# One projection and state-space kernel on eight cores: a new order of units and jobs, tables in the weights' queue, and matmuls on zeros and constants

## The chip, the cores and the metric

The kernel runs on the 8 cores of one Trainium2 chip. Each core takes 64 of the 512 tokens and needs nothing from the others. The metric is device time in microseconds (us) of the slowest core, from the first to the last instruction and what lies around them. Most runs of a kernel agree within 0.3%.

## What is computed

```python
h = rms_norm(x, norm_pre_g)                       # x: 512 tokens x 2048
b_gate, c_gate, v, z_conv, u, z_ssm = split(h @ w_in)      # 6 x 1024 columns
y_conv = b_gate * causal_dwconv(c_gate * v, conv_w, conv_b) * silu(z_conv)
# s5_branch(u): 64 groups, 64 complex states each, 16 inputs
s_t = lam * s_(t-1) + Bbar u_t;   y = gelu(Re(C s_t) + D u_t)
y_ssm = y * sigmoid(y @ w_glu + b_glu) * silu(z_ssm)
out = x + rms_norm(concat(y_conv, y_ssm) @ w_out, norm_post_g)
...
```

All of it is float32.

## The kernel before, in words

Everything hangs on a stream of 136 units of weights, 512 KB each (`weights[i]`, `load` at L374 to L377), which every core reads from memory in full. SP issues them in order, and with them, at places that `X_AT` names, eight pairs of tiles of x (`xs`, 512 KB each). A buffer is free again when PE has counted up `units_done`; there are `RING` = 9 buffers, and `MORE` = 11 that lie in the memory of `hx` (x times gain, split in two parts) and come free only as the last quarter of u is computed.

PE takes the units in the same order (L1189 to L1193). Of them 80 are the chunks c, v, b, zc, zs of the input projection, of this core's 64 tokens (16 units each, c and v with two halo tokens), 32 are the output projection (16 of `mix_top`, then 16 of `mix_low`), 8 are `g` (the GLU matrix) and 16 are `u`. A u unit (L1046 to L1048) covers all 512 tokens for a quarter of the columns, in three products of the rounded part and the remainder, in four steps; it needs `w_hi` from ACT (L561, `HI` = 3 buffers) and `w_lo` from DVE (L806). `U_AT` and `G_AT` say at which places in the stream these stand.

Between the units PE does jobs, each after a given step of the stream (`_JOBS`; a chunk unit counts one step, a u unit four). The jobs turn tokens into channels (`turn`), pick the halo, transpose tables of powers of lambda that POOL has made (`lam`, L1163, waits for `tables_ready`), contract the prior tokens with them (`v`, L1175), make `bu` (L1101) and the output `y` (L1184). u comes in four quarters, so `lam`, `v`, `bu`, `y` stand four times each. PE, ACT and DVE each run through an order that is written out by hand (`_JOBS`, `ACT_ORDER`, `DVE_ORDER`); every engine works strictly in its own order, so one wait holds all behind it. POOL first makes the constants of the recurrence, and then, from L482 on, one table for each quarter; L512 is the copy that counts up `tables_ready`.

Steps that matter below: job `bT` (L1140) transposes B after ACT's `pad` (L654); `sums` and `rows` carry the norms of the tokens; `q` 0 to 3 on DVE (L743 to L770) turn C into its discretised form, with `c_mixed` counted at L770; ACT's `cpad` (L664) waits for that, and behind it in ACT's order stand `chunk` 0 (L591, L596), which takes the c chunk out of PSUM, and so the jobs `halo` 0 (L1151) and `turn` c (L1146) on PE. At the end the squares of the output row are summed (L679, L1197), a root is taken (L719), and the result is scaled and stored.

## Time and profile before

| | us |
|---|---|
| median of 3 runs | 295.88 (295.38 to 296.12) |
| profiled execution | 294.93 |
| span of its slowest core, 3 | 293.1 |
| spans of the others | 285.9 to 292.2 |
| PE busy in that span | 258.2 (88%) |
| POOL, DVE, ACT busy | 152.5, 162.0, 85.9 |
| weights' DMA queue | 77.08 MB, 81.4% of 16 engines |

"Busy" counts matmuls whose ends are modelled. The times in the rows are from the start of the span, 1.8 us shorter than the execution. Of an engine's row the bracket gives the idle time ahead of it and what ended it. The page's granted TensorE clock is 1.00 at 2.4 GHz and 0.50 at 1.2 GHz; a value between is a mean of both.

### The profile page before, as it was taken

How to read it: one execution, taken by the hardware profiler on the slowest of the kernel's cores; microseconds unless marked ns; L12 is line 12 of the kernel's file. 1: busy time of each engine (PE TensorE's matmuls, PEld its weight loads, DVE VectorE, ACT ScalarE, POOL GpSimd, SP SyncE). 2: the span in 40 equal slices, each digit the busy share in tenths (PEclk: the TensorE clock that was granted, in tenths of full speed). 3: DMA queues.
4: the chain of work that ended last, by engine and by line, in shares of the span. 5: the costliest groups of instructions: out<-in, count | busy, mean ns of one | idle time of the engine just before them, and what ended most of it. 6: DMA issues, size and time to landing. Idle time of an engine off the chain costs nothing.

```text
span 293.1 us, 5492 instructions; the slowest of 8 cores (285.9 to 293.1 us)
## 1 busy us (share of the span) xinstructions
PE 258.2 (88%) x2168; PEld 162.4 (55%) x2168; DVE 162.0 (55%) x262; ACT 85.9 (29%) x139; POOL 152.5 (52%) x325
## 2 busy tenths in 40 slices
PE   0599995999999999999999897799999998966970
PEld 0195772668484664857673752466879944322310
DVE  0578746499710089919960997304995018961003
ACT  0756449541322020371001302525310024003011
POOL 0588886999989999999989099100000000000000
PEclk9999996899999999999999999999999999999997
DMA  6999999638659827479579999999969999999943
GB/s 151 303 323 326 316 315 348 241 81 280 186 184 287 276 80 247 183 228 334 177 278 290 300 291 309 321 351 300 366 215 298 327 333 298 315 354 327 359 168 73
DMA packets 21962, 78.66 MB, mean 268 GB/s; under 512 B 2608, under 2 KB 2736, under 8 KB 21936
## 3 DMA queue, kind: packets, MB, share of 16 engines
q1 hardware_dynamic: 21360, 77.08, 81.4%
q10 hardware_dynamic: 576, 1.23, 1.3%
q8 instruction: 17, 0.28, 0.4%
q14 instruction: 9, 0.07, 0.1%
HBM read 77.78 MB, written 0.52 MB: 267 GB/s over the span
## 4 chain that ended last, share of the span: by engine, by line
PE 63%; DMA 21%; DVE 8%; ACT 4%; issue 1%; SPq 1%; DVEq 0%; ACTq 0%
DMA w_raw<-weights 15%; PE psum L1029 12%; PE psum L1046 10%; PE psum L1047 9%; PE psum L1048 9%; PE psum L1075 8%; DMA xs<-window 7%; PE psum L1079 4%; PE psum L1175 3%; PE psum L1163 3%; DVE w_lo L806 1%; ACT w_hi L561 1%; PE psum L1140 1%; DVE prod L850 1%; DVE halves L852 1%
## 5 line engine op out<-in xcount | busy, mean ns | idle before, releaser
L1046 PE MATMUL psum<-w_hi,hx 128*128 128x256 f32 x256 | 75.4, 294 | 4.1 <-DVE w_lo L806 4.1
L1047 PE MATMUL psum<-w_lo,hx 128*128 128x256 f32 x256 | 73.3, 286 | 0.0
L1048 PE MATMUL psum<-w_hi,hx 128*128 128x256 f32 x256 | 73.3, 286 | 0.0
L1046 PEld LDWEIGHTS psum<-w_hi,hx 128*128 128x128 f32 x256 | 50.0, 195 | 13.9 <-DVE w_lo L806 9.5
L1075 PE MATMUL psum<-w_raw,h_own 128*32 128x512 f32 x256 | 44.0, 635 | 10.0 <-DMA w_raw<-weights 10.0
L1047 PEld LDWEIGHTS psum<-w_lo,hx 128*128 128x128 f32 x256 | 50.1, 196 | 0.0
L1048 PEld LDWEIGHTS psum<-w_hi,hx 128*128 128x128 f32 x256 | 50.0, 195 | 0.0
L806 DVE TENSOR_TENSOR w_lo<-w_raw,w_hi 128x1024 fp32r<-128x1024 f32 x16 | 20.9, 1310 | 48.8 <-ACT w_hi L561 48.6
L1029 PE MATMUL psum<-w_raw,h_own 128*64 128x512 f32 x192 | 43.8, 598 | 0.0
L1079 PE MATMUL psum<-w_raw,h_halo 128*32 128x512 f32 x128 | 33.0, 624 | 0.0
L561 ACT ACTIVATE w_hi<-w_raw 128x1024 fp32r<-128x1024 f32 x16 | 16.9, 1058 | 36.5 <-DMA w_raw<-weights 34.6
L850 DVE TENSOR_TENSOR prod<-v_sb,b_nat 128x512 f32<-128x512 f32 x16 | 16.2, 1055 | 19.9 <-ACT v_sb L634 18.3
L1029 PEld LDWEIGHTS psum<-w_raw,h_own 128*64 128x64 f32 x192 | 12.7, 136 | 23.5 <-issue 21.7
L1075 PEld LDWEIGHTS psum<-w_raw,h_own 128*32 128x32 f32 x256 | 9.2, 112 | 23.1 <-issue 12.2
L1029 PE MATMUL psum<-w_raw,mix_low 128*64 128x512 f32 x64 | 15.0, 601 | 3.0 <-DVE mix_low L953 2.3
L626 ACT ACTIVATE lam_t<-psum 128x512 f32<-128x512 f32 x16 | 8.6, 597 | 29.5 <-PE psum L1163 29.4
L1029 PE MATMUL psum<-w_raw,mix_top 128*64 128x512 f32 x64 | 14.5, 595 | 0.7 <-DVE u_own L732 0.7
L1079 PEld LDWEIGHTS psum<-w_raw,h_halo 128*32 128x32 f32 x128 | 7.9, 116 | 13.0 <-issue 13.0
L736 DVE SCALAR_TENSOR_TENSOR hx<-xs,par,hx 128x512 fp32r<-128x512 f32 x16 | 11.4, 754 | 6.5 <-ACT hx L546 6.5
L425 POOL TENSOR_SCALAR prep<-prep 128x32 f32<-128x32 f32 x27 | 13.5, 500 | 2.3
L418 POOL TENSOR_TENSOR turn<-turn 128x16 f32<-128x16 f32 (+5 forms) x24 | 14.3, 597 | 0.0
L419 POOL TENSOR_TENSOR cross<-turn 128x16 f32<-128x16 f32 (+5 forms) x24 | 13.6, 567 | 0.0
(183 smaller groups left out, 384.8 us busy)
## 6 DMA issues: line engine op xcount, KB each, us to landing
w_raw<-weights SPq DMA_DIRECT2D x136, 512.0 KB, 9.9
...
```

The lines of the kernel that those rows point to most:

```text
L418: tt(dst, src, on_both(by[:, 0, :], m), mult)
L419: link(tt(cross[:, :, :, 0:m], src, on_both(by[:, 1, :], m), mult))
L425: return pool.tensor_scalar(out_, in_, s1, None, op0)
L561: act.activation(w_hi[n % HI][:, :], w_raw[BUFFER[i]][:, :], ACT.Copy).then_inc(w_hi_ready, 1)
L806: tt(w_lo[BUFFER[i]][:, :], w_raw[BUFFER[i]][:, :], w_hi[n % HI][:, :].bitcast(F32), sub).then_inc(w_lo_ready, 1)
L850: ins = tt(prod[:, :, :, half, :], v_sb[:, half, :, :, :], by, mult)
L1029: ins = pe.matmul(psum[h * OWN:(h + 1) * OWN, bank, :], left, raw[:, h * N:(h + 1) * N], start=first, stop=last)
L1046: pe.matmul(dst, hx[:, k, 0, ts_], hi[:, cs], start=k == 0 and t % 2 == 0, stop=False)
L1047: pe.matmul(dst, hx[:, k, 0, ts_], lo[:, cs], start=False, stop=False)
L1048: ins = pe.matmul(dst, hx[:, k, 1, ts_], hi[:, cs], start=False, stop=last and t % 2 == 1)
L1075: pe.matmul(psum[at:at + QTOK, bank, :], h_own[:, k, q * QTOK:(q + 1) * QTOK], raw[:, h * N:(h + 1) * N], start=k == 0, stop=k == KT - 1)
L1079: ins = pe.matmul(psum[at:at + QTOK, HALO_BANK[n], :], h_halo[:, k, :], raw[:, h * N:(h + 1) * N], start=k < 2, stop=k >= KT - 2)
```

## The change

It moves u and g units in the stream (the first `U_AT` from 1, 5, 8, 13, 18 to 1, 6, 8, 13, 20, the last from 94 to 92), gives the ring a tenth buffer and takes the third of `w_hi`. Jobs move with them: `bT` 0 and 1 stand one step earlier, `halo` 0 and `turn` c after step 33 in place of 38 (the second step of unit 20 in place of the first of unit 23), `lam` of quarter 0 after 38 in place of 45, of quarter 2 after 74 and 75 (behind units 47 and 48) in place of 94 (inside unit 63), `y` 1 after 99 in place of 105. On ACT `angles` and `pad` 0 stand ahead of the sixth pair of squares, on DVE `q` 0 ahead of the norms. B and C are loaded from SP's queue behind units 7 and 16, not from ACT's when the fourth and sixth pair of x are in. `x_res` and `g_post` are asked for behind unit 110, not 114.

In the tail ACT loads the table of the root ahead of its last wait, and DVE takes the mean ahead of the last product with the gain. On PE stand matmuls of 256 columns whose result nobody reads: 14 of zeros (the tile `y`, zeroed by DVE first) at the start, in the waits up to the first u unit, and 5 of constants in three waits of the last chain.

The diff, with the rest of the two orders cut:

```diff
@@ -49,16 +49,16 @@
 UN = DS // QUARTERS
 CHUNKS = ("c", "v", "b", "zc", "zs")
 COL = {"b": 0, "c": DC, "v": 2 * DC, "zc": 3 * DC, "u": 4 * DC, "zs": 4 * DC + DS}
-U_AT = (1, 5, 8, 13, 18, 23, 31, 38, 47, 52, 63, 77, 88, 92, 93, 94)
-G_AT = (103, 104, 105, 106, 107, 108, 116, 117)
+U_AT = (1, 6, 8, 13, 20, 23, 30, 38, 44, 51, 64, 76, 87, 89, 90, 92)
+G_AT = (107, 108, 109, 110, 111, 112, 113, 114)
 STREAM = [(c, k, 0) for c in CHUNKS for k in range(KT)]
 N_TOP = len(U_AT) + len(STREAM)
 STREAM += [("out", k, half) for k in range(JT) for half in range(2)]
 STREAM += [("out", JT + k, half) for half in range(2) for k in range(JT)]
 UNITS = len(U_AT) + len(G_AT) + len(STREAM)
 
-RING, MORE, HI = 9, 11, 3
-RES_AT = N_TOP + 18
+RING, MORE, HI = 10, 11, 2
+RES_AT = N_TOP + 14
 
 
 def unit_of(i):
@@ -99,8 +99,8 @@
     return FIRST[i] + STEPS[i] - 1
 
 
-X_AT = {0: 0, 1: 2, 2: 2, 3: 6, 4: 7, 5: 7, 6: 10, 7: 11}
-B_LOAD_AT = 3
+X_AT = {0: 0, 1: 2, 2: 3, 3: 6, 4: 7, 5: 7, 6: 10, 7: 13}
+TABLES_AT = (7, 16)
 U_BANK = 0
 CHUNK_BANK = (3, 2)
 HALO_BANK = (4, 7)
@@ -111,17 +111,17 @@
 OUT_BANK = 0
 
 _JOBS = [
-    (19, "bT", 0, 0), (19, "bT", 1, 1), (21, "sums", 0, 0), (22, "bT", 2, 1), (22, "bT", 3, 0), (25, "rows", 0, 1),
-    (29, "uT", 0, 0), (38, "halo", 0, 1), (38, "turn", "c", 0), (45, "lam", (0, 0), 2), (45, "lam", (0, 1), 1),
-    (45, "lam", (0, 2), 0), (46, "lam", (0, 3), 2), (49, "v", (0, 0), 1), (49, "v", (0, 1), 0), (53, "bu", 0, -1),
-    (61, "lam", (1, 0), 0), (61, "lam", (1, 1), 1), (61, "lam", (1, 2), 2), (62, "lam", (1, 3), 0),
-    (67, "v", (1, 0), 1), (67, "v", (1, 1), 2), (67, "y", 0, 0), (67, "uT", 1, 3), (67, "halo", 1, 1),
-    (67, "turn", "v", 2), (91, "bu", 1, -1), (94, "lam", (2, 0), 0), (94, "lam", (2, 1), 1), (94, "lam", (2, 2), 2),
-    (94, "lam", (2, 3), 3), (94, "turn", "b", 0), (105, "y", 1, 1), (109, "turn", "zc", 2), (119, "v", (2, 0), 3),
-    (119, "v", (2, 1), 0), (119, "uT", 2, 1), (119, "lam", (3, 0), 2), (119, "lam", (3, 1), 3),
-    (119, "lam", (3, 2), 0), (119, "lam", (3, 3), 1), (123, "bu", 2, -1), (136, "y", 2, 0), (147, "v", (3, 0), 1),
-    (147, "v", (3, 1), 2), (147, "uT", 3, 3), (147, "turn", "zs", 0), (150, "bu", 3, -1), (163, "y", 3, 0),
-    (167, "turn", "g", 1),
+    (18, "bT", 0, 0), (18, "bT", 1, 1), (21, "sums", 0, 0), (21, "bT", 2, 1), (22, "bT", 3, 0), (24, "rows", 0, 1),
+    (28, "uT", 0, 0), (33, "halo", 0, 1), (33, "turn", "c", 0), (38, "lam", (0, 0), 2), (38, "lam", (0, 1), 1),
+    (38, "lam", (0, 2), 0), (39, "lam", (0, 3), 2), (41, "v", (0, 0), 1), (41, "v", (0, 1), 0), (44, "bu", 0, -1),
+    (54, "lam", (1, 0), 0), (54, "lam", (1, 1), 1), (54, "lam", (1, 2), 2), (55, "lam", (1, 3), 0), (59, "y", 0, 1),
+    (66, "v", (1, 0), 2), (66, "v", (1, 1), 0), (66, "uT", 1, 3), (66, "halo", 1, 2), (66, "turn", "v", 0),
+    (74, "lam", (2, 0), 3), (74, "lam", (2, 1), 2), (75, "lam", (2, 2), 3), (75, "lam", (2, 3), 2),
+    (82, "bu", 1, -1), (90, "turn", "b", 0), (99, "y", 1, 1), (110, "turn", "zc", 2), (117, "v", (2, 0), 3),
+    (117, "v", (2, 1), 0), (117, "uT", 2, 1), (117, "lam", (3, 0), 2), (117, "lam", (3, 1), 3),
+    (117, "lam", (3, 2), 0), (117, "lam", (3, 3), 1), (121, "bu", 2, -1), (134, "y", 2, 0), (144, "v", (3, 0), 1),
+    (144, "v", (3, 1), 2), (144, "uT", 3, 3), (144, "turn", "zs", 0), (149, "bu", 3, -1), (160, "y", 3, 0),
+    (165, "turn", "g", 1),
 ]
 JOB_AT, JOBS_AFTER, JOBS_IN = {}, {}, [0] * len(JOB_BANK)
 BU_AFTER, BU_DONE = [None] * QUARTERS, {}
@@ -135,29 +135,29 @@
     JOBS_AFTER.setdefault(_after, []).append((_what, _which))
 DVE_ORDER = (
     ("own", 0), ("rest", 0), ("sum", 0), ("lo", 0), ("own", 1), ("rest", 1), ("sum", 1), ("rest", 2), ("own", 2),
-    ("sum", 2), ("lo", 1), ("own", 3), ("rest", 3), ("sum", 3), ("rest", 4), ("own", 4), ("rest", 5), ("sum", 4),
-    ("lo", 2), ("own", 5), ("sum", 5), ("rest", 6), ("own", 6), ("rest", 7), ("sum", 6), ("own", 7), ("sum", 7),
-    ("lo", 3), ("norms", 0), ("zero", 0), ("q", 0), ("lo", 4), ("rows", 0), ("q", 1), ("q", 2), ("q", 3), ("lo", 5),
-    ("lo", 6), ("lo", 7), ("piece", (0, 0)), ("piece", (0, 1)), ("piece", (0, 2)), ("piece", (0, 3)),
+    ("sum", 2), ("own", 3), ("rest", 3), ("sum", 3), ("lo", 1), ("own", 4), ("rest", 4), ("rest", 5), ("sum", 4),
+    ("own", 5), ("lo", 2), ("sum", 5), ("own", 6), ("rest", 6), ("sum", 6), ("own", 7), ("rest", 7), ("sum", 7),
+    ("lo", 3), ("q", 0), ("norms", 0), ("zero", 0), ("q", 1), ("rows", 0), ("q", 2), ("lo", 4), ("q", 3), ("lo", 5),
+    ("lo", 6), ("piece", (0, 0)), ("piece", (0, 1)), ("piece", (0, 2)), ("piece", (0, 3)), ("lo", 7),
...
+    ("piece", (1, 1)), ("halo", 1), ("lo", 9), ("piece", (1, 2)), ("turn", "v"), ("y", 0), ("piece", (1, 3)),
...
 )
 ACT_ORDER = (
-    ("round", 0), ("square", 0), ("hi", 0), ("round", 1), ("square", 1), ("round", 2), ("square", 2), ("hi", 1),
-    ("round", 3), ("square", 3), ("round", 4), ("round", 5), ("square", 4), ("hi", 2), ("square", 5), ("round", 6),
-    ("round", 7), ("angles", 0), ("square", 6), ("pad", 0), ("square", 7), ("hi", 3), ("bT", 0), ("bT", 1),
-    ("pad", 1), ("root", 0), ("bT", 2), ("bT", 3), ("hi", 4), ("u", 0), ("decay", 0), ("hi", 5), ("uT", 0),
+    ("round", 0), ("square", 0), ("hi", 0), ("round", 1), ("square", 1), ("round", 2), ("square", 2), ("round", 3),
+    ("square", 3), ("hi", 1), ("round", 4), ("square", 4), ("round", 5), ("angles", 0), ("pad", 0), ("hi", 2),
+    ("square", 5), ("round", 6), ("square", 6), ("round", 7), ("square", 7), ("hi", 3), ("bT", 0), ("bT", 1),
+    ("pad", 1), ("bT", 2), ("root", 0), ("bT", 3), ("decay", 0), ("hi", 4), ("u", 0), ("hi", 5), ("uT", 0),
     ("cpad", 0), ("chunk", 0), ("halo", 0), ("turn", "c"), ("hi", 6), ("lam", (0, 0)), ("lam", (0, 1)),
...
@@ -327,6 +327,7 @@
     w_loaded = [sem(f"w_loaded{s}") for s in range(RAW)]
     w_hi_ready, w_lo_ready, units_done = sem("w_hi_ready"), sem("w_lo_ready"), sem("units_done")
     h_hi_ready, h_ready, h_own_ready = sem("h_hi_ready"), sem("h_ready"), sem("h_own_ready")
+    y_zeroed = sem("y_zeroed")
     halo_zeroed, halo_taken = sem("halo_zeroed"), sem("halo_taken")
     decay_zeroed, decay_ready = sem("decay_zeroed"), sem("decay_ready")
     dve_step, pool_step = sem("dve_step"), sem("pool_step")
@@ -381,6 +382,10 @@
                 if i == at:
                     sp.dma_start(xs[:, 2 * g:2 * g + 2, :], window[:, 2 * g:2 * g + 2, :]).then_inc(x_in[g], 16)
             load(i)
+            if i == TABLES_AT[0]:
+                sp.dma_start(b_nat[:, :, :, :], b_in).then_inc(b_loaded, 16)
+            if i == TABLES_AT[1]:
+                sp.dma_start(c_nat[:, :, :, :], c_in).then_inc(c_loaded, 16)
             if i == RES_AT:
                 sp.wait_ge(units_done, LAST[f"u{QUARTERS - 1}"] + 1)
                 sp.dma_start(x_res[:, :, :], own).then_inc(res_in, 16)
@@ -538,10 +543,6 @@
 
             act.wait_ge(g_in, 16)
             act.wait_ge(x_in[g], 16)
-            if g == B_LOAD_AT:
-                act.dma_start(b_nat[:, :, :, :], b_in).then_inc(b_loaded, 16)
-            if g == B_LOAD_AT + 2:
-                act.dma_start(c_nat[:, :, :, :], c_in).then_inc(c_loaded, 16)
             for k in (2 * g, 2 * g + 1):
                 act.activation(hx[:, k, 0, :], xs[:, k, :], ACT.Copy, scale=col("g_pre", k)).then_inc(h_hi_ready, 1)
 
@@ -712,6 +713,7 @@
             else:
                 take(what, which)
 
+        act.activation(fin[:, 3:4], stats[:, 1, 0:1], ACT.Sqrt)
         act.wait_ge(units_done, UNITS)
         act.wait_ge(z_squared, 1)
         squared_rows(1)
@@ -956,6 +958,7 @@
 
             return tt(z_gained[:, half, :], psum[:, OUT_BANK + half, :], g_post[:, half, :], mult)
 
+        dve.memset(y[:, :, :], 0.0).then_inc(y_zeroed, 1)
         dve.memset(h_halo[:, :, :], 0.0).then_inc(halo_zeroed, 1)
         for what, which in DVE_ORDER:
             if what == "own":
@@ -988,12 +991,12 @@
             else:
                 take(what, which)
 
-        dve.wait_ge(z_squared, 2)
-        link(gained(1))
         mean, root, inv, x_ = (fin[:, c:c + 1] for c in (4, 5, 6, 7))
         dve.wait_ge(rows_summed, 1)
         link(dve.tensor_reduce(mean, psum[:, JOB_BANK[2], 0:2], AXES.X, add))
         ts(mean, mean, 1.0 / D, mult, EPS, add).then_inc(out_mean, 1)
+        dve.wait_ge(z_squared, 2)
+        gained(1)
 
         dve.wait_ge(out_root, 1)
         link(dve.reciprocal(inv, root))
@@ -1014,9 +1017,29 @@
                 pe.wait_ge(u_taken, r * (NTILE + 1) + 2)
                 pe.wait_ge(u_shared, 3)
 
+        def keep_clock(bank, left, right, n):
+
+            for _ in range(n):
+                pe.matmul(psum[:, bank, 0:2 * P], left, right, start=True, stop=True)
+
+        def keep_early(n):
+
+            zeros = y[:, :, :].rearrange("p j t -> p (j t)")
+            keep_clock(U_BANK + 1, zeros[:, 0:P], zeros[:, 0:2 * P], n)
+
+        def keep_late(n):
+
+            keep_clock(CHUNK_BANK[0], ident, par[:, 0:2 * P], n)
+
         def unit(i, step):
             name, k, part = unit_of(i)
             raw = w_raw[BUFFER[i]]
+            if i == U_AT[0] and step == 0:
+                keep_early(1)
+                pe.wait_ge(w_loaded[BUFFER[i]], 16)
+                keep_early(2)
+                pe.wait_ge(w_hi_ready, 1)
+                keep_early(2)
             if name == "u":
                 if step == 0:
                     pe.wait_ge(w_lo_ready, U_AT.index(i) + 1)
@@ -1051,6 +1074,11 @@
             elif name == "out":
                 if k == 0 and part == 0:
                     await_u(QUARTERS - 1)
+                if part == 0 and k == JT:
+                    pe.wait_ge(glu_biased, 1)
+                    keep_late(2)
+                    pe.wait_ge(glu_ready, 1)
+                    keep_late(1)
                 if part == 0 and k % JT == 0:
                     pe.wait_ge(mix_ready, k // JT + 1)
                 mix = mix_top[:, k, :] if k < JT else mix_low[:, k - JT, :]
@@ -1063,6 +1091,9 @@
                     pe.wait_ge(bu_taken, 1)
                 bank = CHUNK_BANK[n % 2]
                 if name == "g":
+                    if k == JT - JQ:
+                        await_taken(pe, "y", QUARTERS - 1)
+                        keep_late(2)
                     if k in (0, JT - JQ):
                         pe.wait_ge(gelu_done, 1 if k == 0 else 2)
                     ins = halves(bank, y[:, k, :], k == 0, k == JT - 1)
@@ -1186,6 +1217,14 @@
                                             start=c == 0, stop=c == 1)
             return ins.then_inc(job_ready[s], 1)
 
+        pe.wait_ge(y_zeroed, 1)
+        keep_early(6)
+        pe.wait_ge(g_in, 16)
+        keep_early(1)
+        pe.wait_ge(x_in[0], 16)
+        keep_early(1)
+        pe.wait_ge(h_own_ready, 1)
+        keep_early(1)
         for i in range(UNITS):
             for step in range(STEPS[i]):
                 unit(i, step)
```

## Rows read from the trace of the kernel before

**Rows 1.** Windows: stretch, us, busy PE PEld DVE ACT POOL, clock, DMA share, GB/s

```profile
36.00:42.00 6.00, 6.00 (x55) 5.57 (x55) 2.69 (x6) 1.34 (x2) 4.89 (x14) 1.00 1.02 316
48.00:54.00 6.00, 6.00 (x32) 2.13 (x30) 2.75 (x4) 5.35 (x8) 3.56 (x17) 0.56 0.84 305
62.00:142.00 80.00, 80.00 (x794) 51.74 (x792) 49.15 (x55) 21.94 (x39) 76.10 (x134) 1.00 0.69 224
168.00:180.00 12.00, 11.07 (x63) 5.49 (x61) 11.93 (x8) 0.68 (x2) 11.81 (x8) 1.00 0.94 296
210.00:222.00 12.00, 12.00 (x90) 9.91 (x90) 11.83 (x17) 3.76 (x4) 0.00 (x0) 1.00 0.84 275
```

**Rows 2.** Chain of waits, last stretch: start us, length us, what

```profile
267.16 16.39 DMA w_raw<-weights
283.60 1.10 PE psum L1029 x4
```

**Rows 3.** Waits of PE: line, releaser, total us, times, longest us

```profile
PE psum L1075 <- DMA w_raw<-weights: 10.0, 1, 10.0
PE psum L1140 <- ACT b_pad L654: 3.4, 1, 3.4
```

**Rows 4.** Chain of waits, from the last of x to the transposes

```profile
42.20 1.33 ACT hx L546 x2
...
47.61 1.94 PE psum L1140 x8
```

**Rows 5.** Chain of waits, PE among its v, u and b units

```profile
73.62 1.00 PE psum L1075 x8
...
78.93 0.32 PE psum L1046
...
81.35 0.50 PE psum L1146 x4
...
133.45 2.73 PE psum L1029 x12
...
142.13 3.58 PE psum L1029 x16
```

**Rows 6.** Timeline of DVE: norms, den, and the products of C

```profile
55.13 0.17 DVE L826 COPY stats<-psum 128x8 f32<-128x8 f32 x1 [3.49 <-PE psum L1123]
...
57.71 0.34 DVE L746 TENSOR_TENSOR prep<-par 128x32 f32<-128x32 f32 x1
...
66.05 0.69 DVE L764 TENSOR_TENSOR c_tmp<-c_nat,per_state 128x512 f32<-128x512 f32 x1
66.65 2.89 DVE L765 TENSOR_TENSOR c_tmp<-c_nat,per_state 128x512 f32<-128x512 f32 x1
...
75.78 1.77 DVE L770 TENSOR_TENSOR c_nat<-c_nat,c_tmp 128x512 f32<-128x512 f32 x1
```

**Rows 7.** Timeline of ACT behind the products of C

```profile
77.59 1.33 ACT L664 ACTIVATE c_all<-c_nat,par 128x512 f32<-128x512 f32 x2 [7.42 <-DVE c_nat L770]
...
79.40 0.68 ACT L596 ACTIVATE tokens<-psum,stats 128x512 f32<-128x512 f32 x1
```

**Rows 8.** Windows view of core 1, columns as in rows 1

```profile
46.00:52.00 6.00, 5.08 (x32) 1.92 (x32) 3.99 (x7) 5.66 (x10) 3.55 (x13) 0.72 0.98 354
```

**Rows 9.** Timeline of POOL: start of the tables, and three ends

```profile
50.59 0.11 POOL L482 MEMSET turn<- 128x8 f32 x1 [2.12 <-DVE square_sum L786]
...
79.58 0.22 POOL L512 COPY powers<-lam 128x16 f32<-128x16 f32 x1
...
108.70 0.21 POOL L512 COPY powers<-lam 128x16 f32<-128x16 f32 x1
...
143.59 0.21 POOL L512 COPY powers<-lam 128x16 f32<-128x16 f32 x1
```

**Rows 10.** Timeline of the tail, DVE and ACT

```profile
286.17 0.16 DVE L995 TENSOR_REDUCE fin<-psum 128x1 f32<-128x2 f32 x1
...
286.72 0.20 ACT L719 ACTIVATE fin<-fin 128x1 f32<-128x1 f32 x1
```

More of the change, by code:

```diff
@@ L142 @@
+    ("own", 5), ("lo", 2), ("sum", 5), ("own", 6), ("rest", 6), ("sum", 6), ("own", 7), ("rest", 7), ("sum", 7),
+    ("lo", 3), ("q", 0), ("norms", 0), ("zero", 0), ("q", 1), ("rows", 0), ("q", 2), ("lo", 4), ("q", 3), ("lo", 5),
+    ("lo", 6), ("piece", (0, 0)), ("piece", (0, 1)), ("piece", (0, 2)), ("piece", (0, 3)), ("lo", 7),
     ("piece", (0, 4)), ("piece", (0, 5)), ("piece", (0, 6)), ("piece", (0, 7)), ("lo", 8), ("piece", (1, 0)),
-    ("halo", 1), ("piece", (1, 1)), ("piece", (1, 2)), ("lo", 9), ("turn", "v"), ("y", 0), ("lo", 10),
@@ L144 @@
-    ("piece", (1, 3)), ("piece", (1, 4)), ("piece", (1, 5)), ("turn", "b"), ("piece", (1, 6)), ("piece", (1, 7)),
-    ("y", 1), ("lo", 11), ("turn", "zc"), ("piece", (2, 0)), ("lo", 12), ("piece", (2, 1)), ("piece", (2, 2)),
-    ("piece", (2, 3)), ("lo", 13), ("piece", (2, 4)), ("piece", (2, 5)), ("piece", (2, 6)), ("piece", (2, 7)),
-    ("lo", 14), ("lo", 15), ("y", 2), ("u", 3), ("piece", (3, 0)), ("turn", "zs"), ("piece", (3, 1)),
-    ("piece", (3, 2)), ("piece", (3, 3)), ("piece", (3, 4)), ("piece", (3, 5)), ("piece", (3, 6)),
@@ L149 @@
-    ("piece", (3, 7)), ("y", 3), ("gated", 0), ("turn", "g"), ("half", 0),
+    ("piece", (1, 1)), ("halo", 1), ("lo", 9), ("piece", (1, 2)), ("turn", "v"), ("y", 0), ("piece", (1, 3)),
+    ("piece", (1, 4)), ("piece", (1, 5)), ("lo", 10), ("piece", (1, 6)), ("turn", "b"), ("piece", (1, 7)), ("y", 1),
+    ("lo", 11), ("turn", "zc"), ("piece", (2, 0)), ("lo", 12), ("piece", (2, 1)), ("lo", 13), ("piece", (2, 2)),
+    ("piece", (2, 3)), ("piece", (2, 4)), ("piece", (2, 5)), ("lo", 14), ("piece", (2, 6)), ("piece", (2, 7)),
@@ L150 @@
+    ("lo", 15), ("y", 2), ("u", 3), ("piece", (3, 0)), ("turn", "zs"), ("piece", (3, 1)), ("piece", (3, 2)),
+    ("piece", (3, 3)), ("piece", (3, 4)), ("piece", (3, 5)), ("piece", (3, 6)), ("piece", (3, 7)), ("y", 3),
+    ("gated", 0), ("turn", "g"), ("half", 0),
 )
 ACT_ORDER = (
-    ("round", 0), ("square", 0), ("hi", 0), ("round", 1), ("square", 1), ("round", 2), ("square", 2), ("hi", 1),
-    ("round", 3), ("square", 3), ("round", 4), ("round", 5), ("square", 4), ("hi", 2), ("square", 5), ("round", 6),
@@ L156 @@
+    ("pad", 1), ("bT", 2), ("root", 0), ("bT", 3), ("decay", 0), ("hi", 4), ("u", 0), ("hi", 5), ("uT", 0),
     ("cpad", 0), ("chunk", 0), ("halo", 0), ("turn", "c"), ("hi", 6), ("lam", (0, 0)), ("lam", (0, 1)),
-    ("lam", (0, 2)), ("lam", (0, 3)), ("hi", 7), ("v", (0, 0)), ("v", (0, 1)), ("lam", (1, 0)), ("lam", (1, 1)),
-    ("lam", (1, 2)), ("u", 1), ("lam", (1, 3)), ("chunk", 1), ("hi", 8), ("decay", 1), ("v", (1, 0)), ("v", (1, 1)),
-    ("uT", 1), ("hi", 9), ("chunk", 2), ("hi", 10), ("lam", (2, 0)), ("lam", (2, 1)), ("lam", (2, 2)),
@@ L160 @@
-    ("lam", (2, 3)), ("decay", 2), ("cpad", 1), ("chunk", 3), ("hi", 11), ("turn", "zc"), ("u", 2), ("v", (2, 0)),
+    ("lam", (0, 2)), ("lam", (0, 3)), ("v", (0, 0)), ("v", (0, 1)), ("hi", 7), ("lam", (1, 0)), ("lam", (1, 1)),
+    ("lam", (1, 2)), ("lam", (1, 3)), ("hi", 8), ("decay", 1), ("u", 1), ("chunk", 1), ("v", (1, 0)), ("v", (1, 1)),
+    ("uT", 1), ("hi", 9), ("lam", (2, 0)), ("lam", (2, 1)), ("lam", (2, 2)), ("lam", (2, 3)), ("chunk", 2),
+    ("hi", 10), ("decay", 2), ("cpad", 1), ("hi", 11), ("chunk", 3), ("turn", "zc"), ("u", 2), ("v", (2, 0)),
```

## The prediction

> **What bounds the kernel now.** I read the end first. The last 16.4 us are a transfer of weights, and PE's last unit starts when it lands at 283.6 [rows 2]: the end is set by DMA. So the question is since when. The windows show it: from 62 to 142 us PE is busy 80.0 of 80.0 us while the DMA engines work 0.69 of the time, as their buffers are held by PE; from 168 to 180 and from 210 to 222 the DMA share is 0.94 and 0.84, and the rates are near what they were in the saturated front, 316 GB/s at 36 to 42 [rows 1]. The kernel has three stages: a front that waits for x, a middle in which PE sets the pace, and a last half in which DMA works almost without a pause. A microsecond won in the front or the middle reaches the end if PE keeps it up to the point where DMA saturates. I take that point as the end of the ninth u unit (unit 47 before), when the b unit behind it starts at 142.1 [rows 5]; call it T.
>
> **The front.** PE first waits 10.0 us for weights, later 3.4 us for `pad` (L654) [rows 3]. That one is behind the last x: x is in at 42.2, and the transposes of B start at 47.6 [rows 4]. The clock was then at 1.2 GHz: the granted share is 0.56 over 48 to 54 us, so (1 - 0.56) x 6 = 2.6 us of full speed are lost [rows 1]. The change puts `angles`, `pad` and `bT` ahead of the last x, so PE no longer waits there: 3.4 + 2.6 = 6.0 us at most. Against it, x comes later. Ahead of its last pair stand 8 x blocks, 13 units and B, 22 blocks of 0.524 MB; before it was 8 + 11 + both tables = 21. One block at 316 GB/s is 1.66 us, so x is in at 43.8. The matmuls on zeros lie in the 10.0 us wait and cost nothing there; they give little either, since the first u unit waits for DVE's remainder and not for PE. If their cover is gone, one costs about 0.22 us (half of one of the two 512-column matmuls of a b unit, 3.58 / 4 = 0.9 us per unit [rows 5]), or 0.45 at the lower clock.
>
> **Who is late next.** This step decides. The job `turn` c moves to the second step of unit 20. PE's work between there and the old place is two v units (5.31 / 4 = 1.33 each) plus one u unit (5.95, less one of its four steps, 1.49): 2.65 + 5.95 - 1.49 = 7.1 us [rows 5]. The old turn ended at 81.35 + 0.50 = 81.85 [rows 5], so the same progress is 74.7 in the new order. PE, 6 us early, would be there near 68. But `turn` c hangs on `chunk` 0, this on `cpad`, this on the products of C on DVE. Before, DVE went from L746 at 57.7 to the end of L770 at 77.55, 19.8 us, with the norms 2.6 us ahead of it (55.1 to 57.7) [rows 6]; then ACT from 77.6 to 80.1, 2.5 us [rows 7]. In the new order DVE can start on this once x is in: 43.8, then 1.33 us of ACT's rounding [rows 4], squares, their sum and the remainder of the fourth u unit, together about 5.2 us: an estimate from the old distance, 50.6 (POOL's start, released by the last sum [rows 9]) less 42.2, of which the 3.4 us of angles and `pad` and their queue are gone and one remainder comes to it. That is 49.0. Then 2.6 + 19.8 gives 71.4; ACT 2.5 gives 73.9; the transposes 0.5 and the semaphores 0.3 give 74.7. So at this step the net gain is 0: PE stands about 5 us in the middle of unit 20. Each product of C ran 1.8 to 2.9 us where the first took 0.69 [rows 6], while POOL made its table, and POOL still does so in that stretch.
>
> The Trainium skill, "SBUF — State Buffer", section "SBUF: two separate sides", says that VectorE with two SBUF inputs and GpSimd take one pair of ports in turn, for a whole instruction each. By that the long products come from POOL's own instructions, and an earlier start doesn't shorten them; if the products were free of it, this wait would be gone, which is the first rival below.
>
> **The clock behind that stall.** Before, waits of 3.4 us were followed by a stretch at 1.2 GHz: core 3 lost 2.6 us [rows 1], core 1 (1 - 0.72) x 6 = 1.7 us [rows 8]. No matmul of the new ones stands in this wait. I bound it by 0 and 2.6 and take 1.7, the smaller of the two seen, as 2.6 was the worst placed. T becomes 142.1 + 0 + 1.7 = 143.8. The Trainium skill, "TensorE: Matmul & The Clock Gate", section "Part 1: The HAM clock gate", holds that the ramp costs under 1% of a typical kernel's span, which bounds what all the new matmuls can give; the sum here doesn't use it.
>
> **POOL.** `lam` of quarter 2 moves from inside unit 63 to unit 47, that is to T. It needs the third table. Before, the tables were ready at 79.6, 108.7 and 143.6 [rows 9], 29.1 and 34.9 us apart; POOL's start waited 2.1 us for the sums, which now come sooner, so all move to 2.1 us earlier: 141.7 [rows 9]. PE's T of 143.8 passes that by 2.1 us; the cover is thin. The tables of quarters 0 and 1 are needed at 82 or later and about 111, against 77.7 and 106.8: covered by 4 us.
>
> **DMA after T.** The tenth buffer: between T and the saturated stretch PE now does four `lam` jobs ahead of the tenth u unit (16 transposes, 2 us), and this takes back all but some 0.2 us of what the buffer gives. Later it doesn't: the pauses of (1 - 0.94) x 12 = 0.7 us and (1 - 0.84) x 12 = 1.9 us [rows 1] came from waiting for a buffer beside units 77 and 88; with ten buffers, and u units two places sooner, they are filled: -2.6 us, between 0 and -2.6. Two buffers of `w_hi` in place of three cost nothing, as the unit that has to end is two u units back. `x_res` behind unit 110 now holds loads 111 on until the last u unit ends; 14 loads are queued behind the ring by then, 14 x 1.66 = 23 us of transfers, so DMA doesn't dry out; without this cover it would be some 1.7 us per unit.
>
> **The tail.** PE's last chain isn't the bound: it waits for weights, not for `mix_low`, in the last unit [rows 2]. The five matmuls on constants and the earlier places there cost and give 0. Of the rest, DVE's mean came at 286.17 and ACT's root at 286.72 [rows 10]. Now the product with the gain (0.69 us) stands behind the mean: the root is earlier, but DVE has the same three instructions to do ahead of the reciprocal. I count 0, between -0.3 and +0.1. The table that is loaded sooner was hidden to 0.2 us.
>
> **The sum.** +1.7 (clock) + 0 (front) - 2.6 (pauses) + 0 (tail) = -0.9 us, and -0.2 from the buffer's rest: -1.1. On the profiled execution that is 294.93 - 1.1 = 293.8; its time lies 0.95 below the median of the runs, so 295.88 - 1.1 = 294.8 for the median.
>
> **Rivals.** (A) The front's gain is kept. The products of C end before PE needs them, and there is no stall: then POOL's third table alone holds T, at 141.7, -0.4; -0.4 - 2.6 = -3.0, 292.9. For it: DVE's products at 0.69 would take 4 us in all and not 11.5. Against it: the rows of 1.8 to 2.9 us.
> (B) Slower: POOL's third table comes later than PE. The pieces of quarter 0 on DVE now lie beside POOL's second table as well; if it then takes 34.9 in place of 29.1 [rows 9], the third is ready at 147.5, and T is 147.5: +5.4 - 2.6 = +2.8, 298.7. It decides from T = 142.1 + 2.6 = 144.7 on, 3.0 us behind the forecast's table. For it: PE, DVE and ACT all have their jobs earlier, POOL has the same 93 us of work. Against it: the pieces leave the third table's stretch when they enter the second's.
> (C) No change: the stall costs 2.6 of clock, or the pauses of DMA are not filled, as the same bytes at the same rate take the same time; the matmuls on zeros don't change what the clock grants where it matters. +2.6 - 2.6 = 0, 295.9.
>
> **How the numbers follow.** Forecast 0.35, A 0.20, B 0.25, C 0.20. A change of under 0.3% (0.9 us) can't be told from none. The forecast at -1.1 is on that edge, so 0.22 of its 0.35 count as faster, 0.11 as same and 0.02 as slower; of C 0.16 as same, and 0.02 as either; B 0.25 slower; A 0.20 faster. Faster 0.44, same 0.27, slower 0.29. The range is from A with its bounds (292.9 less 1.4 for a stall and tail at their ends: 291.5) to B, 298.7.
>
> **What would show it.** In the new profile: the transposes of B end before the last x is in; PE idles 3 to 6 us ahead of L1151 or L1146 near 70 us, released by ACT's `chunk`, and the clock falls there; L770 ends near 71.4; POOL's L512 comes at 77.5, 106.6 and 141.5; the DMA share from 168 to 222 is 0.98 or more; PE's last unit still starts on a landing, near 282.5. The forecast is wrong if L770 ends before 66 (A), if PE waits over 3 us for POOL ahead of the third `lam` (B), or if the end is no longer on DMA.

## The result and the profile after

The changed kernel takes 302.74 us (median of 7 runs, 300.96 to 304.23) where the kernel before takes 296.12 us in the same session: 1.0234 of the time, with a 95% interval of 1.020 to 1.027. It is slower by 6.6 us; 294.8 was forecast, and the range ended at 298.7. In some executions the cores of one die take some per cent longer at a lower granted clock; such runs, among them the 305.16 us of the kernel before, are left out of every ratio, so that e1, e3 and e5 below rest on two runs each.

The end first, from the chain of waits of the changed kernel (slowest core, 2; columns as in [rows 2]):

```profile
265.86 4.80 PE psum L1052 x15
270.66 18.94 DMA w_raw<-weights
289.64 1.10 PE psum L1052 x4
```

The end is still on a landing, now at 289.64; it was 283.60 [rows 2]. So everything comes down to why the last weights land 6.0 us later. What PE waited for, from the view of its waits (line, releaser, total us, times, longest us):

```profile
PE psum L1069 <- DVE w_lo L808: 8.5, 3, 5.7
PE psum L1182 <- ACT halo_c L592: 4.3, 1, 4.3
PE psum L1215 <- DVE state L738: 2.6, 1, 2.6
```

The wait for `pad` is gone [rows 3]. In its place stands one for the remainder of the second u unit (5.7 us), and the one of 4.3 us at the halo job, just ahead of `turn` c. The windows of the same core show both, and what DMA does then (columns as in [rows 1]):

```profile
26.00:32.00 6.00, 2.61 (x12) 2.61 (x13) 5.72 (x10) 5.98 (x10) 5.50 (x8) 0.51 1.00 327
...
76.00:82.00 6.00, 5.24 (x32) 5.27 (x33) 0.00 (x0) 1.98 (x5) 5.15 (x31) 0.72 0.00 0
168.00:222.00 54.00, 51.10 (x429) 33.69 (x428) 28.00 (x42) 15.13 (x23) 8.78 (x19) 1.00 0.99 323
210.00:222.00 12.00, 12.00 (x109) 10.18 (x106) 11.69 (x20) 1.46 (x2) 0.00 (x0) 1.00 0.94 295
```

From 76 to 82 us DMA moves nothing at all. All ten buffers are full, and PE is still in unit 20: its matmuls, two jobs, 4.3 us of waiting and the lower clock behind it took 13.3 us (69.3 to 82.6), in which one buffer came free. Later, from 168 to 222, DMA is busy 0.99 of the time on this core, as forecast; the mean of the eight cores is 0.97, and it was 0.97 before. How much the quiet stretches weigh is seen in windows of 20 us; first the kernel before (core 3), then the changed one (core 2):

```profile
60.00:80.00 20.00, 20.00 (x183) 12.27 (x182) 18.31 (x19) 6.39 (x12) 19.39 (x21) 1.00 0.64 190
80.00:100.00 20.00, 20.00 (x177) 12.22 (x177) 1.23 (x1) 4.09 (x8) 18.51 (x52) 1.00 0.76 244
100.00:120.00 20.00, 20.00 (x233) 13.45 (x228) 15.69 (x24) 2.03 (x3) 18.75 (x46) 1.00 0.62 213
120.00:140.00 20.00, 20.00 (x216) 13.74 (x215) 13.88 (x14) 9.57 (x17) 19.37 (x20) 1.00 0.72 234
140.00:160.00 20.00, 20.00 (x138) 11.83 (x137) 11.06 (x36) 0.69 (x1) 18.44 (x56) 1.00 0.73 237
```

```profile
60.00:80.00 20.00, 15.69 (x119) 8.92 (x118) 15.57 (x13) 6.62 (x13) 19.07 (x35) 0.93 0.57 184
80.00:100.00 20.00, 20.00 (x227) 14.52 (x226) 5.66 (x4) 4.43 (x7) 18.90 (x37) 0.98 0.38 122
100.00:120.00 20.00, 20.00 (x180) 11.09 (x178) 17.48 (x27) 3.23 (x5) 18.76 (x46) 1.00 0.74 249
120.00:140.00 20.00, 20.00 (x221) 12.71 (x216) 3.97 (x4) 6.21 (x12) 19.23 (x27) 1.00 0.70 203
140.00:160.00 20.00, 20.00 (x139) 14.58 (x138) 13.55 (x40) 3.23 (x5) 18.51 (x52) 1.00 0.78 243
```

The DMA shares sum to 3.47 and to 3.17 windows: 69.4 and 63.4 us of work, 6.0 us less in the change, and the last landing is 6.0 us later. On these two cores the two numbers agree. Over all eight they don't: 73.1 and 62.8 us on the mean, while the mean of the last landings goes from 280.4 to 286.7. So some 4 of 10 us were made up behind 160 us, and the agreement above is in part chance.

### The profile page after: what moved, and what is told of

It reads as the page before. It is cut to its first block, busy times and chain, and to the rows that moved or that the text cites. A ratio compares the mean times of both kernels' runs of the same rounds, so it can differ in the third digit from the quotient of the medians.

```text
span 299.2 us, 5568 instructions; the slowest of 8 cores (293.0 to 299.2 us)
## 1 busy us (share of the span) xinstructions
PE 272.2 (91%) x2206; PEld 170.8 (57%) x2206; DVE 155.9 (52%) x263; ACT 85.6 (29%) x140; POOL 155.7 (52%) x325
## 4 chain that ended last, share of the span: by engine, by line
PE 60%; DMA 18%; DVE 14%; ACT 3%; issue 2%; SPq 2%; DVEq 0%; ACTq 0%
PE psum L1052 12%; DMA w_raw<-weights 11%; PE psum L1069 10%; PE psum L1070 9%; PE psum L1071 9%; PE psum L1106 6%; DMA xs<-window 6%; PE psum L1110 4%; PE psum L1194 3%; PE psum L1206 3%; DVE w_lo L808 2%; SPq L378 1%; PE psum L1132 1%; DVE c_nat L768 1%; DVE prod L852 1%
## 5 line engine op out<-in xcount | busy, mean ns | idle before, releaser
L1052 PE MATMUL psum<-w_raw,h_own 128*64 128x512 f32 x192 | 44.9, 601 | 0.0
L1106 PE MATMUL psum<-w_raw,h_own 128*32 128x512 f32 x256 | 39.0, 598 | 0.8 <-DMA w_raw<-weights 0.8
L808 DVE TENSOR_TENSOR w_lo<-w_raw,w_hi 128x1024 fp32r<-128x1024 f32 x16 | 22.0, 1373 | 29.1 <-ACT w_hi L562 28.9
L1110 PE MATMUL psum<-w_raw,h_halo 128*32 128x512 f32 x128 | 31.3, 592 | 0.0
L852 DVE TENSOR_TENSOR prod<-v_sb,b_nat 128x512 f32<-128x512 f32 x16 | 13.3, 872 | 32.5 <-ACT v_sb L635 32.4
L547 ACT ACTIVATE hx<-xs,par 128x512 fp32r<-128x512 f32 x16 | 10.7, 713 | 12.9 <-DMA xs<-window 12.9
L423 POOL TENSOR_TENSOR turn<-turn 128x16 f32<-128x16 f32 (+5 forms) x24 | 13.6, 567 | 0.0
```

Of the source, the lines that this page charges most:

```text
L423: tt(dst, src, on_both(by[:, 0, :], m), mult)
L808: tt(w_lo[BUFFER[i]][:, :], w_raw[BUFFER[i]][:, :], w_hi[n % HI][:, :].bitcast(F32), sub).then_inc(w_lo_ready, 1)
L852: ins = tt(prod[:, :, :, half, :], v_sb[:, half, :, :, :], by, mult)
L1052: ins = pe.matmul(psum[h * OWN:(h + 1) * OWN, bank, :], left, raw[:, h * N:(h + 1) * N], start=first, stop=last)
L1106: pe.matmul(psum[at:at + QTOK, bank, :], h_own[:, k, q * QTOK:(q + 1) * QTOK], raw[:, h * N:(h + 1) * N], start=k == 0, stop=k == KT - 1)
L1110: ins = pe.matmul(psum[at:at + QTOK, HALO_BANK[n], :], h_halo[:, k, :], raw[:, h * N:(h + 1) * N], start=k < 2, stop=k >= KT - 2)
```

## The experiments

They ran on other chips than the pair above, e1 to e4 on one, e5 to e8 on a second, e9 to e12 on a third; there the kernel before takes 297.6 to 297.9 us, so ratios to it are compared. The numbers behind the ratio are means over the eight cores of each profiled execution: DMA busy between 60 and 160 us and the DMA share of 80 to 100 (windows view), the ends of the fourth u unit and of unit 47, and the landings of block 60 and of the last block (releases of the semaphores).

| kernel | ratio (95%) | DMA busy | share | u 4 ends | unit 47 ends | block 60 lands | last lands |
|---|---|---|---|---|---|---|---|
| before | 1 | 73.1 | 0.73 | 59.1 | 139.6 | 150.8 | 280.4 |
| change | 1.023 (1.020-1.027) | 62.8 | 0.49 | 59.6 | 146.0 | 158.5 | 286.7 |
| e1 | 1.013 (two runs: 1.011, 1.016) | 65.5 | 0.49 | 59.2 | 143.3 | 155.7 | 286.4 |
| e2 | 1.006 (1.002-1.009) | 70.1 | 0.59 | 59.5 | 141.4 | 154.3 | 285.1 |
| e3 | 1.023 (1.017-1.030) | 61.2 | 0.45 | 58.9 | 147.1 | 159.2 | 287.8 |
| e4 | 1.002 (0.998-1.005) | 75.0 | 0.73 | 58.7 | 139.0 | 151.0 | 283.0 |
| e5 | 1.017 (1.010-1.025) | | | | | | |
| e6 | 1.008 (1.004-1.012) | 69.5 | 0.50 | 58.9 | 142.9 | 155.6 | 285.1 |
| e7 | 0.985 (0.980-0.991) | 76.4 | 0.75 | 57.8 | 138.2 | 148.5 | 278.1 |
| e8 | 0.996 (0.992-1.000) | 74.3 | 0.69 | 56.3 | 136.9 | 148.5 | 279.9 |
| e9 | 1.021 (1.014-1.029) | 62.8 | 0.50 | 58.7 | 144.9 | 157.4 | 287.0 |
| e10 | 1.011 (1.004-1.019) | 69.8 | 0.53 | 58.6 | 142.6 | 155.4 | 283.0 |
| e11 | 0.988 (0.980-0.996) | 74.5 | 0.72 | 57.2 | 137.6 | 147.6 | 276.9 |
| e12 | 0.992 (0.989-0.995) | 74.9 | 0.75 | 58.4 | 138.7 | 151.6 | 278.9 |

The rows of e5's profiled execution, 309.01 us long, are not in the table. For e1 no interval is on record; its ratio is the mean of two runs, 300.80 and 302.25 us, over the median of the kernel before, 297.56. The change is e11's kernel plus the new plan (places of units, jobs, x and `x_res`, orders of ACT and DVE).

The rows "before" and "change" are the pair's own profiles. e4 is by its ratio the kernel before once more, on the chip of e1 to e3, and yet its DMA busy is 75.0 for 73.1 and its last landing 283.0 for 280.4. So between rows of different chips a difference of 2 to 3 us in these two columns shows nothing.

**The stall at the turn of c.** e1 moves the two jobs:

```
-    (33, "halo", 0, 1), (33, "turn", "c", 0),
+    (36, "halo", 0, 1), (36, "turn", "c", 0),
```

> The changed kernel, with the halo job and the turn of c three steps later (behind unit 21, where PE stands some 3.9 us of work further on). Theory S (the stall): T, the end of unit 47, came 6 us late because PE stood at step 33 for ACT's chunk 0, that hangs on the products of C, and ran at the lower clock behind it. PE's wait of 1.6 to 4.3 us at the halo job goes, T comes back to 142 to 144 and the time to 297.5 to 299.5 (302.7 before this edit). Theory Q (other work of the new plan: the second u unit's remainder, jobs behind T): the stall was only a place where lost time showed, and POOL or DVE holds PE a bit later; T stays at 146 to 148, the time over 301.

e2 leaves the products out:

```
-                tt(c_tmp[0][:, :, :], c_nat[:, 1, :, :], over_h(qi), mult)
...
-                tt(c_nat[:, 1, :, :], c_nat[:, 1, :, :], c_tmp[1][:, :, :], add).then_inc(c_mixed, 1)
+                tt(qi, qi, qr, add).then_inc(c_mixed, 1)
```

> The changed kernel with the six products and sums of C on VectorE left out (C goes into the kernel unmixed, the output is another). Theory S: no wait at the halo job, POOL free of whatever it shares with these products; T at 140 to 143, limited by POOL's third table, and 296 to 298. Theory Q: T stays over 145, time over 300.

In e1 no core waits at the halo job any more, unit 47 ends at 143.3 in place of 147.1 (e3, the same kernel but for the constants, same chip), inside what theory S named. Block 60 lands 3.5 us sooner, but the last one only 1.4 us, and the time falls by about 1 point: 1.013, where S had 1.005 to 1.011 (297.5 and 299.5 over 296.1) and Q over 1.016. S was right on T, and had too much of it reach the end.

e2 goes further: unit 47 at 141.4, 5.7 us sooner than in e3, last landing 2.7 us sooner, and its time falls 1.8 points. From e11 (below) to the change the plan costs 3.5 points, so what e2 takes out is about half of that. It is not the stall alone: with the products DVE loses some 10 us of work as well, and from the fourth u unit to the end of unit 47 PE doesn't wait at all. Still the kernel isn't faster than the one before, and unit 47 ends 2.4 us behind that of e4 (139.0).

**Broken groups of c and v units.** Part of those 2.4 us is in PE's own work, where neither the prediction nor an experiment looked for it. A c or v unit that stands alone between jobs or u units takes longer than one in a group. One alone in the kernel before, core 3, timeline of PE:

```profile
92.86 1.06 PE L1075 MATMUL psum<-w_raw,h_own 128*32 128x512 f32 x8
93.74 1.03 PE L1079 MATMUL psum<-w_raw,h_halo 128*32 128x512 f32 x4
94.70 0.55 PE L1163 MATMUL psum<-par,lam 128*128 128x128 f32 x3
```

That is 94.70 - 92.86 = 1.84 us, while four in a row take 5.31, 1.33 each [rows 5]; two take 2.7 and three 4.4. So every group with an odd number of units costs 0.4 to 0.5 us more. Behind the fourth u unit the old plan has groups of 4, 4, 4, 1, 2, 1 and 5 units, three of them odd; the new one has 3, 3, 2, 3, 3, 3, 1 and 3, seven odd; and e1's edit, which puts two jobs between units 21 and 22, makes it nine. PE's time from the end of the fourth u unit to the end of unit 47, less its waits and what the lower clock costs, is 80.3 us in the kernel before and in e11, 82 in the change and in e2, and 83 in e1 and e10 (means of the eight cores). So the new plan lengthens PE's work by 1.6 us, and e1's edit, and e6's and e10's with it, by 1.2 us more: they take a stall out and put part of it back. No experiment changes the groups and nothing else, so this price is read from rows and not tested.

**The matmuls on zeros and constants.** e3 takes them out of the change, e4 puts them into the kernel before:

```
-                pe.matmul(psum[:, bank, 0:2 * P], left, right, start=True, stop=True)
+                pass
```

> The changed kernel without any of the matmuls on zeros and on constants; their waits stay. Theory S: they neither cost nor give: 302.7 within 0.6, T at 146 +- 0.7. Rival K: they cost, by reaching the first u unit early at full clock and so having the clock fall behind the next wait (the granted clock is 0.5 at 26 to 33 us in the changed kernel): then the low clock moves, unit 6 ends 2 us or more earlier, and the time falls under 301.

> The kernel before, with the matmuls on zeros and constants and nothing else of the change. Theory S: same as before, 296.1 within 0.6. Rival K: slower by 1 us or more, with the lower clock behind the wait ahead of the second u unit; or, if they help as meant, 295 or less with the first two u units sooner.

e3 has the ratio of the change, 1.023, and e4 that of the kernel before within its interval, 1.002. The matmuls cost and give nothing that these runs can tell from none, as forecast; rival K falls.

**The jobs behind T.** e5 puts back `lam` of quarter 2 and `bu` 1, with the orders that go with them; e6 has e1's edit as well.

```
-    (74, "lam", (2, 0), 3), (74, "lam", (2, 1), 2), (75, "lam", (2, 2), 3), (75, "lam", (2, 3), 2),
-    (82, "bu", 1, -1), (90, "turn", "b", 0), (99, "y", 1, 1),
+    (91, "bu", 1, -1), (94, "lam", (2, 0), 0), (94, "lam", (2, 1), 1), (94, "lam", (2, 2), 2),
+    (94, "lam", (2, 3), 3), (94, "turn", "b", 0), (105, "y", 1, 1),
```

> The changed kernel, with the inputs' job bu of quarter 1 and the four lam jobs of quarter 2 put back to where the kernel before has them (behind units 61 and 64, in place of 55 and 47), and ACT's and DVE's orders of these steps with them. Theory J (jobs ahead of the ring): after 10 u units both kernels free the buffer of the 64th load, but the change puts 2.0 + 1.9 us of transposes and inputs ahead of that, and the tenth buffer takes back only one unit, 0.9 us. Then the landing of block 60 comes 3 us sooner than with the change alone (155.5 to 156), and the time is 2 to 3 us lower: ratio to the kernel before 1.013 to 1.017 (1.023 for the change). Theory P (only T, the end of unit 47, counts): T falls by the 2.0 us of lam at most without an effect on what follows, the ratio stays 1.020 or more.

> Both undone: the jobs of e5_jobs_late, and the halo job and the turn of c three steps later as in e1_turn_late. Theory S with J: the two delays stand one behind the other on PE and add: block 60 lands at 152 to 153, ratio 1.000 to 1.008. If only one of them decides, the ratio is that of the better of the two alone (1.013 or more).

e5's 1.017 is at the end of what theory J named, but its interval holds P's 1.020 and the change's 1.023 too. Of its profile cores 4 to 7 can be read: block 60 lands at 157.3 there, and at 158.1 on the same cores of the change, where J had it 3 us sooner. e6 is at 1.008, with an interval well clear of the change's: the two together take 1.5 points off, about what they take one by one (1.0 and 0.6 by the middle values). That is the edge of its forecast of 1.000 to 1.008; block 60, forecast at 152 to 153, landed at 155.6, as in e1 (155.7). So the stall and the jobs together are a cause; that the jobs are one by themselves isn't shown; and something else of the plan costs too.

**The parts without the plan.** e7 is the kernel before with one line changed; e8 has the tables in the weights' queue and `angles` and `pad` sooner on ACT; e11 has all but the plan.

```
-RING, MORE, HI = 9, 11, 3
+RING, MORE, HI = 10, 11, 2
```

> The kernel before with 10 buffers of weights and two of the rounded weights in place of 9 and 3, nothing else. The prediction's step 6: the pauses of DMA at 168 to 222 us are filled, -2.6 us, ratio 0.991. Rival: the saturated half moves its bytes at a rate that the buffers don't set, and one buffer more lets one load go 0.9 us sooner: -0.9 to 0, ratio 0.997 to 1.000. With two of the rounded weights ACT's rounding may now wait for a u unit: then up to +1.

> The kernel before with the front of the change alone: both tables in SP's queue (B behind load 7, C behind load 16), angles and pad ahead of the last x on ACT. PE's wait of 1.0 to 3.4 us for pad goes. Theory S: the gain lives up to the turn of c at step 38, where c_mixed is as late as before (70 to 77), and the kernel keeps 0 to 2 us of it: ratio 0.993 to 1.000. Rival A (the front's gain is kept): unit 20 ends 3 us sooner and so does unit 47; ratio under 0.992. Rival X: x later by a block delays the first four u units and PE loses what it won: 1.000 to 1.005.

> The changed kernel with the whole plan of the kernel before: its places of u and g units, of x, x_res and the jobs, and its orders of ACT and DVE but for angles and pad ahead of the last x. What is left of the change: tables in the weights' queue, ten buffers and two of the rounded weights, the matmuls on zeros and constants, the tail. Theory S (the plan costs all that was lost): e7's 0.985 and e8's 0.996 add: 0.980 to 0.986. Rival: ring and front gain the same idle time of DMA and don't add: 0.985 to 0.990. If it is over 0.995, something besides the plan costs.

The tenth buffer alone takes 1.5% off, 4.3 us, more than either theory gave it by the middle value; the interval ends at the 0.991 of the first. The windows of e7, core 3:

```profile
66.00:72.00 6.00, 6.00 (x53) 4.79 (x56) 5.93 (x4) 0.00 (x0) 5.92 (x3) 1.00 0.63 221
...
168.00:222.00 54.00, 52.09 (x417) 33.51 (x414) 33.19 (x43) 15.66 (x24) 12.58 (x24) 0.93 0.96 301
210.00:222.00 12.00, 12.00 (x90) 9.91 (x89) 10.33 (x14) 2.63 (x3) 0.00 (x0) 1.00 0.86 239
```

The pause at 210 to 222 is still there on this core: 0.86, where it was 0.84 [rows 1]. DMA works 76.4 us between 60 and 160, against 74.3 in e8 on the same chip, 73.1 in the pair's kernel before and 75.0 in e4; its mean share from 168 to 222 is 0.97, against 0.96, 0.97 and 0.93. So part of the gain is ahead of 160 us; how much of it, the spread between the executions with nine buffers leaves open. The front (e8) is worth 0.4% by the middle value, with an interval that reaches 1: the fourth u unit ends 2.8 us sooner (56.3 for 59.1) and unit 47 2.7 us sooner (136.9 for 139.6), but the last landing only 0.5. In e11 the two don't add by their middle values: 0.988, between e7 and e8, though its interval also holds the 0.981 at which they would. The whole cost of the change is in the plan: from 0.988 to 1.023.

**What of the plan.** e9 puts the second u unit back, e10 does this and the edits of e5 and e1.

```
-U_AT = (1, 6, 8, 13,
+U_AT = (1, 5, 8, 13,
-    ("sum", 2), ("own", 3), ("rest", 3), ("sum", 3), ("lo", 1),
+    ("sum", 2), ("lo", 1), ("own", 3), ("rest", 3), ("sum", 3),
-    ("round", 3), ("square", 3), ("hi", 1),
+    ("hi", 1), ("round", 3), ("square", 3),
```

> The changed kernel with the second u unit back at place 5 and its rounding (hi 1) and remainder (lo 1) back in their old places in ACT's and DVE's orders. Theory F (the front's gain was spent there): PE doesn't stand 3 to 5.7 us for that remainder after having run ahead; the fourth u unit ends at 56.5 to 57.5 (59.6 in the change, 59.1 before). But the turn of c still waits for the products of C, so unit 20 ends at 77 to 79 as now and of the 2 to 3 us at most 1 reaches the end: ratio 1.017 to 1.023. Rival: PE passes the turn sooner as well and the ratio falls to 1.013 or less.

> All three undone in one kernel: second u unit as in e9, turn of c as in e1, jobs of quarters 1 and 2 as in e5. If the three places are the whole cause, the kernel is as the kernel before with ten buffers: ratio 0.985 to 0.992. If the order of the work in the middle (u units 9 and 10 and the v, uT, halo and turn jobs by 1 to 3 units sooner, counted in units) costs by itself, it stays near 1.000, with the landing of block 54 at 141 or later (136.2 in e7).

e9 gains nothing: 1.021. From the waits of PE in it, core 0:

```profile
PE psum L1069 <- DVE w_lo L808: 6.6, 2, 4.3
PE psum L1182 <- ACT halo_c L592: 3.7, 1, 3.7
```

The wait for a remainder is still there, a unit or two later (the fourth u unit ends at 58.7, not at 56.5 as theory F had it), and the next stall takes the rest. e10 stays at 1.011 with block 54 landing at 143.9, against 136.2 in e7: so it is nearer to the second of its two outcomes. What is left of the plan costs 2.3 points, from e11 to e10, and the intervals lie apart. Unit 47 ends some 5 us later in e10 than in e11, same chip: 1.4 us of that is there at the fourth u unit, 0.8 are waits and the lower clock behind them, and 2.7 are the broken groups of units. The rest is looked for in the order of work in the middle.

**Is it the order in the middle?** e12 tests that mechanism in e7's kernel, by one number:

```
-U_AT = (1, 5, 8, 13, 18, 23, 31, 38, 47, 52,
+U_AT = (1, 5, 8, 13, 18, 23, 31, 38, 44, 52,
```

> The kernel of e7 (before with ten buffers), with the ninth u unit at place 44 in place of 47 and nothing else moved. PE's work up to unit 47 is the same. Theory D (what counts is how many buffers PE has freed, not how much work it has done): units 44 to 46 end 6 us later, DMA stands for their buffers while it has nothing else to move, and of these idle 3 to 5 us of DMA 1 to 3 are not made up: ratio 0.989 to 0.995. Rival W (only the sum of PE's work ahead of a point counts): the same 0.985 as e7.

It is at 0.992, with an interval (0.989 to 0.995) above e7's middle and where theory D put it; the two intervals do overlap, at 0.989 to 0.991. So by the time alone rival W isn't ruled out; the traces show the mechanism. Unit 47 ends at 138.7 (138.2 in e7, 137.6 in e11), so PE has done the same work; but block 54 lands at 139.8 and not at 136.2 (135.2 in e11, same chip), block 60 at 151.6 and not at 148.5 (147.6). Windows of core 4 of e7, then of e12:

```profile
120.00:132.00 12.00, 12.00 (x149) 6.46 (x144) 6.10 (x5) 5.66 (x11) 11.53 (x18) 1.00 0.83 253
132.00:144.00 12.00, 10.81 (x76) 8.08 (x75) 11.72 (x18) 1.06 (x1) 11.39 (x19) 1.00 0.83 248
```

```profile
120.00:132.00 12.00, 12.00 (x163) 8.34 (x156) 6.53 (x7) 5.93 (x11) 11.37 (x20) 1.00 0.81 251
132.00:144.00 12.00, 9.33 (x55) 4.89 (x54) 11.77 (x12) 1.06 (x1) 11.70 (x13) 1.00 0.64 174
```

DMA has less to do from 132 to 144, 0.64 for 0.83: (0.83 - 0.64) x 12 = 2.3 us. Over the eight cores its mean share from 120 to 140 is 0.626 for 0.80, 3.5 us less, and from 140 to 160 it is 0.975 for 0.859, so 2.3 us are made up at once. The last landing shows 0.8 us against e7 and 2.0 against e11, the ratio to e7 0.7%, 2.0 us.

**What stays open.** Of the plan's middle, the change also puts `lam` 0, `v` 0, `bu` 0, `lam` 1 and `y` 0 four to eight units sooner, and moves u units by one to three. Every kernel with these has a DMA share of 0.45 to 0.59 from 80 to 100 us, every one without them 0.69 to 0.75. How much of the 2.3 points between e10 and e11 is theirs, and how much is the later end of unit 47 with the broken groups, is argued from e12, this share and PE's rows; kernels that move only these jobs back, or the ninth u unit the other way, or that keep c and v units in pairs under the new plan, were not run, nor was e8 with e7 alone.

## Why the prediction was wrong, step by step

- **What bounds the kernel.** Right that the end is on a landing. Wrong was the step that made T, the end of unit 47, the one number that counts. T moved by 6.2 us on the slowest core (148.3 for 142.1) and the end by 6.0, which looks like a proof. Two comparisons, each on one chip, show that it isn't: e8 has T 1.3 us sooner than e7 (136.9 for 138.2) and the last landing 1.8 us later (279.9 for 278.1), and e12 has T 1.1 us behind e11 and the last landing 2.0. What fits these rows is how many buffers PE has freed by each moment while DMA could still take them. e2 doesn't decide it: against e4, same chip, both its T and its last landing are 2.1 to 2.4 us late.
- **The sum for T.** Forecast were +0 and +1.7 us of clock. What came, from the end of the fourth u unit to the end of unit 47 on the slowest cores, is 88.0 us for 80.3: the stall 4.3, the clock behind it 1.7, the broken groups of c and v units 1.7, together 7.7. PE had been ahead by 1.5 us at the fourth u unit (60.3 for 61.8), which leaves 6.2. The step that failed is the net 0: the stall was to be paid by a front that was 6 us ahead, and the front was 1.5 ahead. The broken groups it put at nothing without a reason; it priced each v unit at the 1.33 us of a group of four.
- **The front.** `pad` no longer waits, as forecast, and x came later as forecast. That this is worth up to 6.0 us up to the turn failed: PE ran ahead into the second u unit's remainder, 5.7 us and the clock at 0.51 behind it. I had put the first u unit's wait on DVE's remainder and not asked the same of the second, although x sets both. Over the eight cores the fourth u unit ended at 59.6 for 59.1, so on the mean nothing was won.
- **The turn of c.** The mechanism was right, its size not. The products end at 74.7 on core 2 (71.4 forecast), at 65.3 to 75.4 on all. PE came to the halo job at 72.4, not near 68, and stood until 76.8, and the turn ended at 79.0, 4.3 us behind the 74.7 of the forecast. The timeline of DVE in the change, core 2:

```profile
62.66 0.70 DVE L767 TENSOR_TENSOR c_tmp<-c_nat,per_state 128x512 f32<-128x512 f32 x1
63.39 2.76 DVE L768 TENSOR_TENSOR c_nat<-c_nat,per_state 128x512 f32<-128x512 f32 x1
66.19 2.81 DVE L808 TENSOR_TENSOR w_lo<-w_raw,w_hi 128x1024 fp32r<-128x1024 f32 x1
68.92 2.39 DVE L770 TENSOR_TENSOR c_nat<-c_nat,per_state 128x512 f32<-128x512 f32 x1
...
74.60 1.21 DVE L808 TENSOR_TENSOR w_lo<-w_raw,w_hi 128x1024 fp32r<-128x1024 f32 x1
```

- **The clock behind the stall.** 1.7 us forecast; (1 - 0.72) x 6 = 1.7 us lost at 76 to 82. Right there, but the same price was due a second time, at 26 to 32: (1 - 0.51) x 6 = 2.9 us.
- **POOL.** The tables came at 76.7, 105.7 and 139.9 on core 2 (77.5, 106.6 and 141.5 forecast), and rival B fell on that core. But core 3 waited 5.0 us for the second table, which I had called covered by 4 us: with `lam` 1 five units sooner the cover was gone. It is not the slowest core, so this is not in the 6.2 us above.
- **DMA after T.** -2.6 us was read on one core. There the pauses were filled: 0.94 at 210 to 222 and 0.99 over 168 to 222. Over the eight cores the share at 210 to 222 was 0.92 before and is 0.91 in the change, so they were smaller than priced and were not filled. That the tenth buffer gains was right, its size was not: 4.3 us in e7, for the 2.8 of the sum. For the buffer I set four `lam` jobs against 1.66 us of DMA. Also `bu` 1 stood ahead of the same load, 1.9 us more of PE, and what the buffer gives PE's side is one unit, 0.9 us.
- **The tail.** 0 forecast; from PE's last matmul to the last step of DVE are 293.77 - 290.74 = 3.03 us, and 287.79 - 284.70 = 3.09 before. So the 0 was right. e4 and e11 show no cost of the tail or of the matmuls on constants.

The last steps of the tail in the change, timeline of DVE and ACT, which answer to [rows 10]:

```profile
291.84 0.16 DVE L996 TENSOR_REDUCE fin<-psum 128x1 f32<-128x2 f32 x1 [7.71 <-PE psum L1236]
...
292.11 0.68 DVE L959 TENSOR_TENSOR z_gained<-psum,g_post 128x512 f32<-128x512 f32 x1
292.23 0.20 ACT L721 ACTIVATE fin<-fin 128x1 f32<-128x1 f32 x1 [0.77 <-DVE fin L735]
```

The root starts 0.39 us behind the mean's reduction and not 0.55 [rows 10], as its table is already loaded, and the reduction no longer stands behind the product with the gain (292.11, now behind it).
